# Two-layer streaming encoder on eight cores: y stored as 80 rows, a shorter lead for the weight splits, h scaled ahead of its shift

## The diff under test

The output y becomes an array of 80 rows: the stores take rows 9 to 88 of x instead of all 89 (the first 15 rows were never used by the host). The lead of the splits is 3 units up to the step of the last group of h, and 4 after it, instead of 8 throughout. The multiplication of xT by the scale and 1/rms moves from the step "h" to a step of its own right behind the one that makes the scale. In the step "h" the low part of a tile now follows the shift of the next tile, instead of all four shifts.

```diff
-LEAD = 8
+LEAD = 4
+LEAD_EARLY = 3
...
             unit("ada", SHIFT0[j], p)
             if p == 2:
                 expand(SCALE0[j])
+                add("h_scale", j=j)
...
     splits = 0
+    whole = [s for s in STEPS if s.kind == "h" and s.j == 3][0].last_unit
     for s in STEPS:
-        while splits < len(SPLITS) and SPLITS[splits].unit <= s.last_unit + LEAD:
+        ahead = LEAD_EARLY if s.last_unit <= whole else LEAD
+        while splits < len(SPLITS) and SPLITS[splits].unit <= s.last_unit + ahead:
             before = place_before(SPLITS[splits])
             if before is not None and before.unit >= s.last_unit:
                 break
...
-OUTS = (("y", (M, D)), ...
+Y_AT = M - 80
+OUTS = (("y", (M - Y_AT, D)), ...
...
                 sp.wait_ge(y_fin, j + 1)
-                sp.dma_start(o["y"][:, COL * j:COL * j + COL], x[:, COL * j:COL * j + COL]).then_inc(y_done, 16)
+                sp.dma_start(o["y"][:, COL * j:COL * j + COL], x[Y_AT:M, COL * j:COL * j + COL]).then_inc(y_done, 16)
...
                 elif s.kind == "h":
                     ks = range(4 * s.j, 4 * s.j + 4)
-                    for k in ks:
+                    for k in (*ks, ks[-1] + 1):
+                        if k <= ks[-1]:
+                            dve.wait_ge(x_scaled, k + 1)
+                            dve.scalar_tensor_tensor(out=xT[:, k], in0=row_mask[:], scalar=mod[:, 0, k:k + 1], in1=xT[:, k],
+                                                     op0=ALU.mult, op1=ALU.add).then_inc(x_shifted, 1)
+                        if k > ks[0]:
+                            dve.wait_ge(x_shifted, k)
+                            dve.wait_ge(h_upper, k)
+                            dve.tensor_tensor(h_lo[:, k - 1], xT[:, k - 1], h_hi[:, k - 1].bitcast(F32), ALU.subtract).then_inc(h_ready, 1)
+                elif s.kind == "h_scale":
+                    for k in range(4 * s.j, 4 * s.j + 4):
                         dve.scalar_tensor_tensor(out=xT[:, k], in0=xT[:, k], scalar=aff[:, 0, k:k + 1], in1=rstd[:],
                                                  op0=ALU.mult, op1=ALU.mult).then_inc(x_scaled, 1)
-                    for k in ks:
-                        dve.wait_ge(x_scaled, k + 1)
-                        dve.scalar_tensor_tensor(out=xT[:, k], in0=row_mask[:], scalar=mod[:, 0, k:k + 1], in1=xT[:, k],
-                                                 op0=ALU.mult, op1=ALU.add).then_inc(x_shifted, 1)
-                    for k in ks:
-                        dve.wait_ge(x_shifted, k + 1)
-                        dve.wait_ge(h_upper, k + 1)
-                        dve.tensor_tensor(h_lo[:, k], xT[:, k], h_hi[:, k].bitcast(F32), ALU.subtract).then_inc(h_ready, 1)
```

More of the change, by code:

```diff
@@ L489 @@
           ("given_p", (P, NK)), ("q_rows", (DQK, HEADS, M)), ("weights", (len(UNITS), P, UNIT)))
-OUTS = (("y", (M, D)), ("k", (HEADS, P, M)), ("v", (M, HEADS * P)), ("ckv", (M, LORA)), ("kpe", (DQK, M)), ("pool", (2, STATE, D)))
+Y_AT = M - 80
+OUTS = (("y", (M - Y_AT, D)), ("k", (HEADS, P, M)), ("v", (M, HEADS * P)), ("ckv", (M, LORA)), ("kpe", (DQK, M)), ("pool", (2, STATE, D)))
 K_PAIRS = HEADS // 2
@@ L1583 @@
     outs = [dict(y=r["out_y"], v=r["out_v"], ckv=r["out_ckv"], k=r["out_k"].transpose(2, 0, 1), kpe=r["out_kpe"].T) for r in res]
-    prompt = lambda name: np.concatenate([t[name][HALO:M] for t in outs[:PROMPT_CORES]], axis=0)[0:NP]
-    sample = lambda name: outs[PROMPT_CORES][name][HALO:HALO + NS]
-    return (C(prompt("y")).reshape(1, NP, D), C(sample("y")).reshape(1, NS, D),
+    own = lambda rows, at: rows[HALO - at:HALO - at + OWN]
+    prompt = lambda name, at=0: np.concatenate([own(t[name], at) for t in outs[:PROMPT_CORES]], axis=0)[0:NP]
+    sample = lambda name, at=0: own(outs[PROMPT_CORES][name], at)[0:NS]
+    return (C(prompt("y", Y_AT)).reshape(1, NP, D), C(sample("y", Y_AT)).reshape(1, NS, D),
             C(prompt("k")).reshape(1, 1, NP, HEADS, P), C(prompt("v")).reshape(1, 1, NP, HEADS, P), C(prompt("ckv")).reshape(1, 1, NP, LORA),
```

## The program it belongs to

```python
cond = jax.nn.silu(c)
for i in range(DEPTH):                                   # DEPTH = 2
    mod = (cond @ w_ada[i] + b_ada[i])[:, None, :]       # w_ada: 2048 x 6144
    shift, scale, gate = jnp.split(mod, 3, axis=-1)
    h = _rmsnorm(x, g_norm[i]) * (1 + scale) + shift
    ...                                                  # i = 0: attention from z = h @ w_in; i = 1: pool mixer
    x = x + gate * y
return _rmsnorm(x, g_final), ...                         # y, 2048 wide; then the new k, v, ckv, kpe, pool rows
```

## Baseline

| | |
|---|---|
| time, median of 3 runs | 992.04 us (991.76 to 992.24) |
| the profiled execution | 992.88 us, span 990.4 us on its slowest core (core 4) |
| spans of the cores | 969.1 to 990.4 us |
| TensorE matmul busy | 802.6 us (81%) |
| VectorE, ScalarE busy | 440.3 us (44%), 362.3 us (37%) |
| HBM read | 244.93 MB |
| chain that ended last | PE 61%, DMA 20%, ACT 5%, DVE 5%, issue 5% |
| store of ckv (89 x 512 f32, 178 KB, issued by GpSimd) | 3.7 us from issue to landing |

### Its profile

One profiled execution on the slowest core, in us unless ns is written; L12 is line 12 of the kernel. 1 busy time (PEld: TensorE's weight loads), 2 busy tenths in 40 slices (PEclk: granted clock), 3 DMA queues, 4 the chain that ended last, 5 costly groups with the idle time before them and its releaser, 6 DMA issues.

```text
span 990.4 us, 13892 instructions; the slowest of 8 cores (969.1 to 990.4 us)
## 1 busy us (share of the span) xinstructions
PE 802.6 (81%) x4806; PEld 565.4 (57%) x4806; DVE 440.3 (44%) x560; ACT 362.3 (37%) x510; POOL 24.1 (2%) x49
## 2 busy tenths in 40 slices
PE   0647495889898898999996799888998689998940
PEld 0215273567676676677763587666875356665520
DVE  3223404343353335343513423343566378887850
ACT  3202102123243435243412233332456358776630
POOL 2000000110000000000001000000000000000000
PEclk9968797889999989999998789999999799999985
DMA  8995867899986748677783476444879989999910
GB/s 234 327 338 201 268 221 265 277 331 254 296 293 203 265 119 302 207 264 223 289 297 106 184 276 234 170 177 129 279 273 315 323 300 335 333 333 329 337 73 25
DMA packets 68027, 247.74 MB, mean 250 GB/s; under 512 B 8444, under 2 KB 8520, under 8 KB 67008
## 3 DMA queue, kind: packets, MB, share of 16 engines
q1 hardware_dynamic: 64728, 235.19, 71.1%
q0 software_dynamic: 3232, 11.68, 4.3%
HBM read 244.93 MB, written 1.91 MB: 249 GB/s over the span
## 4 chain that ended last, share of the span: by engine, by line
PE 61%; DMA 20%; ACT 5%; DVE 5%; issue 5%; SPq 1%; DVEq 0%; ACTq 0%
PE banks L743 59%; DMA w_raw<-in_weights 20%; ACT w_hi L997 2%; DVE w_lo L1171 2%; PE banks L755 1%; ACT pd L1083 1%; DVE st L1298 1%; ACT h_hi L1058 0%; SPq L672 0%; ACT L1126 0%; DVE pd L1334 0%; ACT pt L1097 0%; SPq L668 0%; DVE xT L1222 0%; DVE st L1301 0%
## 5 line engine op out<-in xcount | busy, mean ns | idle before, releaser
L1171 DVE TENSOR_TENSOR w_lo<-w_raw,w_hi 128x1024 fp32r<-128x1024 f32 x233 | 280.1, 1223 | 243.8 <-ACT w_hi L997 241.3
L997 ACT ACTIVATE w_hi<-w_raw 128x1024 fp32r<-128x1024 f32 x233 | 243.0, 1056 | 242.5 <-DMA w_raw<-in_weights 151.2
L743 PE MATMUL banks<-w_raw,cond 128*32 128x256 f32 x1536 | 112.8, 436 | 83.7 <-ACT ada_rows L1004 42.6
L743 PE MATMUL banks<-h_hi,w_hi 128*128 128x512 f32 (+1 forms) x336 | 138.8, 413 | 11.4 <-DVE w_lo L1171 11.4
L743 PE MATMUL banks<-h_lo,w_hi 128*128 128x512 f32 (+1 forms) x336 | 136.3, 406 | 0.0
L743 PE MATMUL banks<-h_hi,w_lo 128*128 128x512 f32 (+1 forms) x336 | 135.5, 403 | 0.0
L743 PEld LDWEIGHTS banks<-w_raw,cond 128*32 128x32 f32 x1536 | 49.0, 119 | 137.5 <-issue 117.0
L743 PE MATMUL banks<-w_hi,h_hi 128*89 128x512 f32 x240 | 98.5, 410 | 9.2 <-DVE w_lo L1171 4.3
L743 PE MATMUL banks<-w_hi,h_lo 128*89 128x512 f32 x240 | 96.3, 401 | 0.0
L743 PE MATMUL banks<-w_lo,h_hi 128*89 128x512 f32 x240 | 96.2, 401 | 0.0
L743 PEld LDWEIGHTS banks<-h_hi,w_hi 128*128 128x128 f32 (+1 forms) x336 | 65.7, 195 | 32.3 <-issue 16.8
(11 more groups left out here) (224 smaller groups left out, 770.2 us busy)
## 6 DMA issues: line engine op xcount, KB each, us to landing
w_raw<-in_weights SPq DMA_DIRECT2D x439, 512.0 KB, 8.2
xT<-in_xT SPq DMA_DIRECT2D x4, 1024.0 KB, 14.7
v_p<-in_given_v POOLq DMA_DIRECT2D x5, 512.0 KB, 31.6
kT<-in_given_k POOLq DMA_DIRECT2D x4, 544.0 KB, 13.8
given_c<-in_given_c POOLq DMA_DIRECT2D x1, 1024.0 KB, 21.6
x<-in_x_rows POOLq DMA_DIRECT2D x1, 712.0 KB, 7.5
scale_b<-in_scale_pool POOLq DMA_DIRECT2D x1, 712.0 KB, 12.6
gfin_b<-in_gfin POOLq DMA_DIRECT2D x1, 712.0 KB, 10.3
```

What stands on the lines that cost most here:

```text
L743: return pe.matmul(out, lhsT, rhs, start=start, stop=stop)
L997: act.activation(hi[:, w.high], raw[:, w.slot], ACT.Copy).then_inc(w_upper, 1)
L1171: dve.tensor_tensor(lo[:, w.slot], raw[:, w.slot], hi[:, w.high].bitcast(F32), ALU.subtract).then_inc(w_lower, 1)
```

## On the chip

Run time went down by 5.4%.

The changed kernel took 939.22 us (median of 10 runs) beside 993.68 us for the kernel before in the same rounds. The ratio is 0.9462 with a 95% interval of 0.944 to 0.9484. On the 992.04 us measured first that is 938.7 us, 53 us less. The forecast was 946 us, within 932 to 959.

What follows compares the result with a forecast made beforehand. Two stretches set the time: the final stores of y through one DMA engine, and the early stage, load-bound but stalled by ScalarE's queued splits. 992 - 25 (stores) - 21 (early stage) = 946 us, range 932 to 959.

Steps and rivals of the forecast that it cites:

- The tail: End of kernel, four stores of y: 80 rows use sixteen DMA engines instead of one, about 25 us less.
- The store taken as a yardstick: End of kernel: 178 KB store of ckv took 3.7 us, so the end comes 4 to 5 us after last scaling.
- The early lead: Early stage: three splits ahead instead of eight shrinks four 14 us waits to about 6; two thirds of 32, 21 us.
- The loads as bound: Early stage: bound by weight loads, 1.6 us each, which it cannot beat; so two thirds of 32 us counted.
- The later lead: Outside the early stage: only four splits can be open, so four ahead instead of eight gives 0 us, give or take 5.
- The order of h: Early stage: scaling of h taken out of the chain gives about 2.7 us per group, overlapping with the shorter waits.
- The way to the other side: Later, during softmax: shorter leads expose 21 splits of 1.06 + 1.23 us, returning 48 us, for 994 us; slower 0.01.

## Looking back

### Why the prediction was right

The main causes of the 53 us are two. The stores of y at the end, issued by SyncE, went through one of sixteen DMA engines, since 89 rows share no divisor with 16; with 80 rows they go through sixteen, and that change alone took the kernel from 993 to 965.4 us. And ScalarE, in order, had splits of weights up to eight places on queued ahead of h and of the copy of the finished modulation (ada) row that TensorE needed, so that both came only after such a unit had landed, and one after the other; with the leads put back to 8 the changed kernel took 964.5 instead of 939.2 us. The forecast, 946 us against 939.2, named both. Several steps of its working were off, and they partly made up for each other.

- **The tail.** Forecast: some 30 us of store at 24 GB/s shrink to 4 or 5, so 25 us less. Right. From the beginning of the final scaling to the end 32.25 us became 5.35 us on core 0, 26.9 us, and the run with this change alone gained 28 us. One store landed in 2.2 us, where the forecast took 3.7 us from the store of ckv, hence most of the 2 us that it was short. That the row count decides was an extrapolation from 89 and 128 rows; it is shown by the run with 79 rows, fewer bytes, which took 964.8 us, with 6% of the DMA engines busy at 25 GB/s. The Trainium skill (DMA: Bandwidth & Descriptors, "Why a DMA increments its semaphore by 16 and not by 1") says that such a copy takes the largest number of engines up to 16 that divides the slowest dimension of both its sides; 80 rows in 2.2 us against 79 and 89 rows at a sixteenth agree with it.
- **The store taken as a yardstick.** The forecast said that 89 rows go through one engine and took the time of a sixteen-engine store from the store of ckv, which has 89 rows itself. The two do not fit together: its 178 KB at 24 GB/s would be 7.6 us, and it took 3.7. That store is issued by GpSimd, and the 89-row transfers of GpSimd were not held to one engine (a load of 712 KB landed in 7.5 us). That 3.7 us came near the truth for the 80-row stores of SyncE was luck.
- **The early lead.** Forecast: four waits of 14 us shrink to about 6 us each, because the awaited load is three places on and no longer seven; that is 32 us, of which two thirds, 21 us, were counted, as the stage cannot beat its loads. The size came out: the last low part of h began 22.7 us earlier, some 5 of them by the new order of h, and with the later lead left at 8 the early lead took the kernel from 964.5 to 943.6 us, 21 us. The working did not. On the core that it was read from the four waits were 13.5, 14.0, 10.5 and 4.6 us, 42.6 in all and not 56; on core 0 they fell by 23 us and not by 32; and the two thirds were a guess, so 21 is in part luck. The longest wait did become 5.4 us, but not through a nearer load: ahead of TensorE's first long wait ScalarE waited for the same unit in both kernels, and it landed at 69.4 and 69.5 us. The copy began 9.5 us after that landing before, and 1.0 us after it now, because h and a second split no longer come between.
- **The loads as bound.** The loads' share of the DMA engines in that stage rose from 0.83 to 0.96, which leaves little more to gain; but no run isolates this bound. The run that was to show it, with an early lead of 2 in place of 3, brought in another wait and took 19 us more, so the step rests on the share alone.
- **The later lead.** Forecast: no effect, because four high buffers cap the splits anyway. This step was off. By the order of steps the cap does not reach 38 splits that stand behind runs of ada units; for them the lead decides. With the later lead put back to 8 the kernel took 943.6 us, 4 us more, inside the 5 us that the forecast allowed. Of the stages only attention was shorter in the traces. It added to the gain.
- **The order of h.** Forecast: 2.7 us a group, mostly hidden. With the old order put back the last low part of h began 5 us later and the first K rows came at the same time. The time, 945.8 us with an interval of about 11 us, can't settle its worth, and at lead 8 the medians differ by under 1 us. The mean span of a core was 4 us shorter with the new order at either lead. So it shortens the average core by about 4 us; how much of that reaches the slowest one is open.
- **The way to the other side.** Forecast: in the later stages, where ScalarE and VectorE are busy with softmax, a shorter lead lays splits bare, at worst 48 us of them. That did not happen; attention became shorter. A like danger is real in the early stage one place further: with lead 2 TensorE waited 15.1 us for low parts, 11.0 of them for ones that stood behind the 2.7 us scaling on VectorE, and the kernel took 958.3 us. By the order of steps it is the scaling, moved ahead of the shift, that stands in front of these low parts at lead 2 and behind them at lead 3; lead 2 with the old order was not run.

Step by step the medians are 993.2 us, 965.4 with the 80-row store, 964.5 with the new order of h, 943.6 with the early lead and 939.2 with the later one: 28, 1, 21 and 4 us. Such a chain adds up to the whole by its making; taken off the changed kernel instead, the store is worth 25.6 us (the run with 79 rows). The forecast had 25 + 21. The terms that were too small were the tail, by up to 3 us, and the later lead, by 4 us.

### What to carry to other kernels

Look at the DMA share of any stretch in which one transfer stands alone: 0.06 is one engine of sixteen, and for a transfer that SyncE issues a row count that is a multiple of 16 (80 for 89, with rows nobody reads among them) is worth far more than the bytes. The issuing engine is worth a look as well. On an engine that works in order, look for work queued ahead whose data is not there yet, and ask what urgent small work stands behind it: the wait for the data may stay, but nothing should follow it that could have been done during it. Then choose the lead by what may come between, since one place too few (2 for 3) lost 19 of the 21 us or so that the early lead had won.

### What the runs showed of the hardware

- A store of 79 or 89 rows by SyncE ran at 25 GB/s on one DMA engine, and its issue was slow too: four issues took 12.99 us with 79 rows and 15.45 us with 89, against 2.30 us with 80.
- Transfers of 89 rows issued by GpSimd were faster: a store of 356 KB landed in 3.1 us, one of 178 KB in 3.7 us, a load of 712 KB in 7.5 us. The four stores of y, 712 KB by SyncE, took some 30 us.
- Short waits went with more than their length in lost time. TensorE's matmuls of 512 columns took 0.39 us each before a wait of 3.66 us, 0.63 us for 3 us from shortly after it, and then 0.39 us again. Over the early stage with lead 2 the same matmuls were busy 5.6 us longer (mean granted clock 0.84 for 0.88), beside 8.3 us more of waits. The two levels of the granted clock are 1.2 and 2.4 GHz, and these means lie between them.
